# A hybrid decoder block on eight cores: inversion by columns in seven beats, its blocks loaded in pairs of chunks, and two groups of loads issued sooner

## Chip, cores and metric

The kernel runs on the 8 cores of one Trainium2 chip. The metric is the device time of the slowest core in microseconds, as the median of the runs. Every core computes the keys and values of the whole sequence for itself, and the output of two blocks of 128 rows of its own.

## What is computed

One layer over x of 1 x 2048 x 1024 in float32. After a normalisation, one projection feeds three mixers (a gated delta rule, a differential attention, a short gated convolution); their outputs are gated, merged and projected again. What the change touches is the delta rule. In every chunk and head it needs the inverse of a unit lower triangular matrix:

```python
lower = jnp.where(strict, jnp.einsum('bhncd,bhnsd->bhncs', k_beta, k) * decay, 0.0)
unit_lower = lower + jnp.eye(GDN_CHUNK, dtype=lower.dtype)
sol = lax.linalg.triangular_solve(unit_lower, rhs, left_side=True, lower=True, unit_diagonal=True)
...
def step(state, inp):
    u_c, w_c, qk_c, q_dec_c, k_dec_c, g_last_c = inp
    v_new = u_c - w_c @ state
    o_c = q_dec_c @ state + qk_c @ v_new
    state = state * g_last_c[..., None, None] + jnp.einsum('bhcd,bhce->bhde', k_dec_c, v_new)
    return state, o_c
```

and the attention, whose four heads take their keys one head after the other:

```python
s = jnp.einsum('bqhmd,bkhmd->bhmqk', q_blk, k).astype(jnp.float32)
```

The kernel works on 16 chunks of 128 rows (`TILES`) instead of 32 of 64. Matrices are multiplied as a high and a low part, in three products each (`mm3`), so every weight tile is first copied to its high part by ScalarE, and GpSimd (for a few tiles VectorE) then forms the low part.

## The kernel before

It is written by engine, with the order of the work written out by hand and joined by semaphores.

**Units and beats.** The whole-sequence projections are 16 units of 128 columns: keys and values of the delta rule (8 units, `k` and `v`), then keys and values of the attention (`K` and `V`). A unit is four blocks of 512 positions (`rb`), each 24 matmuls in `full_block`. The 32 blocks of the last 8 units are the beats (`BEATS`); beat n is unit `u`, block `rb`, and `rb` is 0 in beats 0, 4, 8 and so on. The first 16 beats are K beats. Beside the block, each beat carries a piece of the delta rule's chunks c = n - 2 (`GRAM_FROM`) and those just behind:

- SP loads `kT` and `dec` of chunk c + 1 (`load_gram`), stores `ktok` of chunk c - 1 and `low` of chunk c - 2, and in the first beat of a unit loads the weights of the next one (`load_wide`). `dec` has four buffers, so its load waits until the `low` of four chunks before has been stored; `kT` and `ktok_a` have two.
- TensorE computes the block, transposes `kT` of chunk c (L1130) and forms the products of the keys (`heads`, L1043) once `low` of chunk c - 2 exists, so that a bank is free.
- ScalarE copies the transposed keys to `ktok_a` (when the store of two chunks before has landed), takes the squares, the exponentials of `dec`, and in K beats copies the block to `stage`. In the second beat of a unit it copies the next unit's weights to their high part (`wide_high`).
- GpSimd adds the mask to `dec`, forms in K beats the low part `raw` from `stage`, and in the second beat of a unit the low part `w_r` of the next unit's weights (`wide_low`). TensorE's first block of that unit waits for it (`wf_lo`).
- VectorE makes `low` from the product and `dec` (`chunk_low`) and takes the block out of its bank (`take_block`).

**Inversion.** Diagonal blocks of 32 x 32 of `low` are inverted by VectorE, eight chunks at a time (`BATCH`): the 128 partitions hold 4 blocks x 8 chunks x 4 heads. `load_blocks` brings them from `low_all` to `inv_L` with four DMAs of 32 x 32 x 32, all at once. `inverse_rows` then goes row by row: row i of all columns is a multiply of the rows above (`inv_prod`) and a reduction. The even and the odd columns are two independent halves, so no pass waits for the one just before. The first inversion has its 31 rows spread over the beats 13 to 18, the second over 20 to 27 (`INV_FROM`, `INV_BEATS`, `inverse_groups`). ScalarE turns the result (`invert_turn`), and SP stores both forms to `diag` (`store_inverse`). The second starts when the first is stored, and its blocks are loaded when the first is done.

**Own blocks and chunks.** Behind the beats come 56 own units (`own_block`, numbered o), whose weights run through four slots: `load_own(o)` waits until own unit o - 3 is computed. Five of them stand ahead of the chunk loop. Each chunk loads `vT`, `kT_c`, `low`, `ktok` and four `Ts` pieces from `diag` (`load_chunk`). The queue has `load_own(4)`, `load_chunk(0)`, `load_own` of 5, 6 and 7, `load_chunk(1)`. The `Ts` loads wait for GpSimd to have zeroed the tiles. The last chunk's turn carries four own units (35 to 38).

**Attention.** Two items (own row blocks) per head; `scores` of an item start ahead of the turn that finishes the one before. Keys of a head are two DMAs of 1 MB into one of two buffers (`load_keys`); those of head 1 are issued behind the own loads of turn j = -1.

## Time and profile before

| | us |
|---|---|
| median of 3 runs | 863.18 |
| all runs | 863.38, 856.93, 863.18 |
| the profiled execution | 856.74 |
| its span on the slowest core (6) | 854.9 |
| spans of the cores 0 to 7 | 843.4, 850.7, 844.6, 849.4, 854.3, 847.2, 854.9, 844.2 |
| TensorE busy in the span | 809.3 (95%) |
| VectorE, GpSimd, ScalarE busy | 495.3 (58%), 360.5 (42%), 344.4 (40%) |
| beats | about 214 to 423 |
| first inversion on VectorE, second | 309 to 359, 367 to 410 |
| chunk loop | 438 to 658 |
| TensorE busy in 345 to 428 | 83.00 of 83.00 |

How to read it: the span runs from the first to the last instruction of core 6, and every time below counts from its start. The profiled execution's own time is 1.8 us longer than that span. An engine's busy time is the sum of its instructions; with TensorE busy 95% of the span, idle time of another engine tells nothing by itself. What tells something is where TensorE waits, and what released it. A name such as `kT` stands for all buffers of that name.

### The profile page before, as it was taken

The page shows a single profiled execution, that of the slowest core. Times are in us where ns is not written, and L with a number is a line of the kernel's source. Part 1 is how long each engine was busy: PE and PEld are TensorE (multiplying, and loading weights), DVE is VectorE, ACT ScalarE, POOL GpSimd, SP SyncE. Part 2 cuts the span into 40 slices and gives each one's busy share as a digit, 9 for nine tenths or more (in the row PEclk, how much of TensorE's full clock was granted, in tenths as well). Part 3 has the DMA queues.
Part 4 walks back from the last instruction along what each step waited for, and adds up shares of the span by engine and source line. Part 5 has one row for each costly group of instructions (what it writes and reads, how often), then busy time and mean ns, then how long its engine had stood idle before and what let it go on. Part 6 is the DMA issues. An engine that isn't in the chain of part 4 may idle for free.

```text
span 854.9 us, 13461 instructions; the slowest of 8 cores (843.4 to 854.9 us)
## 1 busy us (share of the span) xinstructions
PE 809.3 (95%) x5077; PEld 705.7 (83%) x5077; DVE 495.3 (58%) x910; ACT 344.4 (40%) x671; POOL 360.5 (42%) x221
## 2 busy tenths in 40 slices
PE   4999999999998989999989999999999699999997
PEld 3677888888887867888879999999999588989885
DVE  4893958655421249869563236464534466664883
ACT  5771212111455644400223342543234546556651
POOL 3781101111333424111356656665755646545610
PEclk9999999999999998999999999999999899999999
DMA  6521222223888998461486677866979856916971
GB/s 193 180 99 49 105 93 74 74 74 96 147 201 213 231 235 241 132 194 51 150 245 187 189 199 204 270 186 170 241 180 253 213 153 181 245 61 201 278 254 50
DMA packets 114192, 145.17 MB, mean 170 GB/s; under 512 B 32272, under 2 KB 80592, under 8 KB 110800
## 3 DMA queue, kind: packets, MB, share of 16 engines
q1 hardware_dynamic: 105984, 123.31, 52.1%
q10 hardware_dynamic: 8144, 21.01, 7.6%
q8 instruction: 41, 0.67, 0.3%
q14 instruction: 23, 0.19, 0.1%
HBM read 107.55 MB, written 36.73 MB: 169 GB/s over the span
## 4 chain that ended last, share of the span: by engine, by line
PE 73%; DMA 13%; DVE 7%; SPq 3%; issue 2%; ACT 2%; POOL 0%; DVEq 0%; ACTq 0%
PE bank L1037 18%; PE bank L1038 17%; PE bank L1039 17%; PE bank L1043 9%; DMA low_all<-dec 7%; DVE s_buf L1841 2%; DMA stage<-x_pieces 2%; DMA k_in<-k_parts 2%; PE bank L1289 2%; PE bank L1077 1%; DVE xT_lo L1841 1%; PE bank L1327 1%; PE bank L1312 1%; DVE inv_prod L1838 1%; PE bank L1264 1%
## 5 line engine op out<-in xcount | busy, mean ns | idle before, releaser
L917 POOL TENSOR_TENSOR w_r<-w_slot,w_r 128x1024 fp32r<-128x1024 f32 x68 | 170.4, 2506 | 223.1 <-ACT w_r L1430 220.4
L1037 PE MATMUL bank<-xT_hi,w_r 128*128 128x512 f32 x512 | 206.3, 403 | 11.4 <-DVE xT_lo L1841 9.7
L1038 PE MATMUL bank<-xT_lo,w_r 128*128 128x512 f32 x512 | 201.4, 393 | 0.0
L1039 PE MATMUL bank<-xT_hi,w_r 128*128 128x512 f32 x512 | 201.3, 393 | 0.0
L1430 ACT ACTIVATE w_r<-w_slot 128x1024 fp32r<-128x1024 f32 (+1 forms) x74 | 74.6, 1029 | 152.4 <-DMA w_slot<-w_full 79.8
L1037 PE MATMUL bank<-xo_hi,w_r 128*128 128x256 f32 (+1 forms) x448 | 132.2, 295 | 1.6 <-POOL w_r L917 1.6
L1038 PE MATMUL bank<-xo_lo,w_r 128*128 128x256 f32 (+1 forms) x448 | 127.1, 284 | 0.0
L1039 PE MATMUL bank<-xo_hi,w_r 128*128 128x256 f32 (+1 forms) x448 | 126.8, 283 | 0.0
L1037 PEld LDWEIGHTS bank<-xT_hi,w_r 128*128 128x128 f32 x512 | 97.8, 191 | 35.0 <-DVE xT_lo L1841 12.0
L1038 PEld LDWEIGHTS bank<-xT_lo,w_r 128*128 128x128 f32 x512 | 97.7, 191 | 20.5 <-issue 1.0
L1039 PEld LDWEIGHTS bank<-xT_hi,w_r 128*128 128x128 f32 x512 | 97.4, 190 | 20.9
L1037 PEld LDWEIGHTS bank<-xo_hi,w_r 128*128 128x128 f32 x448 | 85.4, 191 | 3.8 <-POOL w_r L917 2.0
L1038 PEld LDWEIGHTS bank<-xo_lo,w_r 128*128 128x128 f32 x448 | 85.4, 191 | 0.9 <-issue 0.5
L1039 PEld LDWEIGHTS bank<-xo_hi,w_r 128*128 128x128 f32 x448 | 85.3, 190 | 0.0
L1841 DVE SCALAR_TENSOR_TENSOR stage<-raw,vec,stage 128x2048 f32<-128x2048 f32 x24 | 66.6, 2777 | 0.9
L917 POOL TENSOR_TENSOR raw<-raw,stage 128x512 fp32r<-128x512 f32 x16 | 17.6, 1101 | 80.8 <-ACT stage L1430 80.8
L1838 DVE TENSOR_TENSOR inv_prod<-inv_Tt,inv_L 128x2 f32<-128x2 f32 (+45 forms) x122 | 44.2, 402 | 8.0 <-DMA inv_L<-low_all 7.9
L1838 DVE TENSOR_TENSOR state<-state_d,bank 128x512 f32<-128x512 f32 x14 | 9.6, 688 | 64.6 <-PE bank L1043 64.6
L917 POOL TENSOR_TENSOR pairM<-low,consts 128x512 f32<-128x512 f32 x16 | 21.0, 1311 | 61.3 <-DMA ktok<-ktok_all 61.3
L1841 DVE SCALAR_TENSOR_TENSOR xT_lo<-stage,vec,xT_hi 128x512 fp32r<-128x512 f32 x32 | 42.2, 1372 | 2.8 <-ACT xT_hi L1430 2.8
L1838 DVE TENSOR_TENSOR raw<-bank,rs_pre 128x512 f32<-128x512 f32 x36 | 23.8, 684 | 32.1 <-PE bank L1039 29.8
L2210 DVE CUSTOM_DVE_ANT_0 s_buf<-bank,alibi 128x512 f32<-128x512 f32 x48 | 30.9, 684 | 19.7 <-PE bank L1289 19.6
(229 smaller groups left out, 1432.5 us busy)
## 6 DMA issues: line engine op xcount, KB each, us to landing
w_slot<-w_own SPq DMA_DIRECT2D x56, 512.0 KB, 5.1
kv_saved<-stage ACTq DMA_DIRECT2D x8, 1024.0 KB, 4.1
k_in<-k_parts SPq DMA_DIRECT2D x8, 1024.0 KB, 10.0
w_slot<-w_full SPq DMA_DIRECT2D x14, 512.0 KB, 4.2
stage<-x_pieces SPq DMA_DIRECT2D x6, 1024.0 KB, 5.7
wb_raw<-w_branch SPq DMA_DIRECT2D x24, 256.0 KB, 4.6
kT<-kv_saved SPq DMA_DIRECT2D x16, 256.0 KB, 6.6
dec<-cum_rows SPq DMA_DIRECT2D x16, 256.0 KB, 5.6
```

Of the source, the lines that this page charges most:

```text
L917: return pool.tensor_tensor(out_, a, b, op)
L1037: pe.matmul(dst, lhs[0], rhs[0], start=first, stop=False)
L1038: pe.matmul(dst, lhs[0], rhs[1], start=False, stop=False)
L1039: return pe.matmul(dst, lhs[1], rhs[0], start=False, stop=last)
L1043: last = pe.matmul(dst[:, h * P:(h + 1) * P], lhs[:, h, :], rhs[:, h, :], start=True, stop=True)
L1077: last = pe.matmul(bank[AB_BANK + rb][0:4 * H, :], w_ab[:, k, :], x[:, k, rb * R:(rb + 1) * R], start=start, stop=stop)
L1264: last = pe.matmul(bank[2][0:HALF, h * HALF:(h + 1) * HALF], T11[:, h, :], Z2[:, h, :], start=True, stop=True)
L1289: last = pe.matmul(bank[n % SCORE_BANKS][:, 0:w], q_in[:, h, m, part, t * P:(t + 1) * P].bitcast(F32R), k_in[h % 2][:, m, g * R:g * R + w] ...
L1430: return act.activation(out_, in_, func, **kw)
L1838: return dve.tensor_tensor(out_, a, b, op)
L1841: return dve.scalar_tensor_tensor(out_, a, s, b, op0, op1)
L2210: dve.tensor_tensor_reduce(s_buf[p][:, m, g * R:g * R + w], bank[n % SCORE_BANKS][:, 0:w], alibi[t][:, g * R:g * R + w], 1.0, -3e38, ALU.a ...
```

## The change

Six edits, all of them of order, shape or place; the result stays the same.

1. `inverse_rows` goes by columns: with column j of the inverse complete, its product with column j of `inv_L` (read down the column, a step of 32 elements) is subtracted from all columns to the right. Two halves of the rows as before, two passes per half (a multiply and a subtract in place of a multiply and a reduction). `inverse_groups` spreads the 31 columns by their new cost.
2. The inversions run over the beats 14 to 19 and 21 to 27.
3. The blocks of the first eight chunks come in four groups (`load_block_pair`), each four DMAs of 8 x 32 x 32, in the SP beats 6, 8, 10 and 12, behind `load_gram` and ahead of the stores. Those of the second eight still come at once.
4. In SP's beat `load_gram` stands ahead of `load_wide`. The next unit's weights are made high and low in the third beat of a unit (`rb == 2`), not the second.
5. `load_chunk(0)` stands ahead of `load_own(4)`.
6. The two halves of the keys of head 1 are issued behind the loads that follow own units 37 and 38, in the last turn of the chunk loop; before, both stood behind the loads of turn j = -1.

```diff
--- before.py
+++ after.py
@@ -99,7 +99,8 @@
 DECS = 4
 BATCH = 8
 GRAM_FROM = 2
-INV_FROM, INV_BEATS = (13, 20), (6, 8)
+INV_FROM, INV_BEATS = (14, 21), (6, 7)
+PAIR = 2
 
 FIRST_OWNS = 5
 DVE_LOWS = (2, 4)
@@ -159,9 +160,9 @@
 
 def inverse_groups(groups):
 
-    cost = [0.4 + 2e-3 * i * i for i in range(SUB)]
-    whole, out, so_far = sum(cost[1:]), [[] for _ in range(groups)], 0.0
-    for i in range(1, SUB):
+    cost = [0.6 + 2e-3 * (SUB - 1 - i) * (i + 1) for i in range(SUB - 1)]
+    whole, out, so_far = sum(cost), [[] for _ in range(groups)], 0.0
+    for i in range(SUB - 1):
         out[min(groups - 1, int(so_far / whole * groups))].append(i)
         so_far += cost[i]
     return out
@@ -715,6 +716,15 @@
                 sp.wait_ge(C["low"], c + 1)
                 sp.dma_start(low_all[c].rearrange("h p r -> p h r"), dec[c % DECS][:, :, :]).then_inc(low_st[c % 2], 16)
 
+            def load_block_pair(c):
+
+                for n in range(2):
+                    sp.wait_ge(low_st[n], 16 * (c + PAIR) // 2)
+                for s in range(SUBS):
+                    at, first = slice(s * SUB, (s + 1) * SUB), (s * BATCH + c) * H
+                    sp.dma_start(inv_L[first:first + PAIR * H, :, :], low_all[c:c + PAIR, :, at, at].rearrange(
+                        "c h i j -> (c h) i j")).then_inc(C["inv_ld"], 16)
+
             def load_blocks(b):
 
                 for n in range(2):
@@ -740,13 +750,13 @@
             sp.wait_ge(cum_stored, 16)
             load_gram(0)
             for n, (u, rb) in enumerate(BEATS):
-                if rb == 0 and u + 1 < len(FULL):
-                    load_wide(WIDE.index(u + 1))
                 c = n - GRAM_FROM
                 if 0 < c + 1 < TILES:
                     load_gram(c + 1)
-                if c == BATCH + 2:
-                    load_blocks(0)
+                if rb == 0 and u + 1 < len(FULL):
+                    load_wide(WIDE.index(u + 1))
+                if PAIR + 2 <= c <= BATCH + 2 and (c - 2) % PAIR == 0:
+                    load_block_pair(c - 2 - PAIR)
                 if 0 <= c - 1 < TILES:
                     store_ktok(c - 1)
                 if 0 <= c - 2 < TILES:
@@ -792,8 +802,8 @@
                     sp.dma_start(Ts[p][at, :, at], diag[b, s, c % BATCH].rearrange("t h i j -> i (t h) j")
                                  ).then_inc(diag_ld[p], 16)
 
+            load_chunk(0)
             load_own(4)
-            load_chunk(0)
             for o in range(1, 4):
                 load_own(o + 4)
             load_chunk(1)
@@ -807,6 +817,10 @@
                     if c == TILES and o == CHUNK_OWNS[c][1]:
                         early_over(sp)
                         load_values(0)
+                    if c == TILES and o == CHUNK_OWNS[c][2]:
+                        load_keys(1, [0])
+                    if c == TILES and o == CHUNK_OWNS[c][3]:
+                        load_keys(1, [1])
                 if c + 2 < TILES:
                     load_chunk(c + 2)
                 if 2 <= c < 2 + OWN_TILES:
@@ -875,8 +889,6 @@
                 for o in att_owns(j):
                     store_own(o - 1)
                     load_own(o + 4)
-                if j == -1:
-                    load_keys(1)
                 h, t = j // OWN_TILES, j % OWN_TILES
                 if t == 0 and 0 <= h < H - 1:
 
@@ -956,7 +968,7 @@
                     part, high = raw[0][:, GDN_CONV - 1:][:, rb * R:(rb + 1) * R], stage[0][:, rb * R:(rb + 1) * R]
                     pool.wait_ge(staged, len(CONVS) + n + 1)
                     tt(part.bitcast(F32R), part, high, ALU.subtract).then_inc(k_low, 1)
-                if rb == 1 and u + 1 < len(FULL):
+                if rb == 2 and u + 1 < len(FULL):
                     wide_low(WIDE.index(u + 1))
             own_low(0)
             own_low(1)
@@ -1603,7 +1615,7 @@
                         last = f(dec[c % DECS][:, h, :], dec[c % DECS][:, h, :], ACT.Exp, scale=-1.0,
                                  bias=log_coef[:, c, h:h + 1])
                     last.then_inc(C["dec"], 1)
-                if rb == 1 and BEAT_UNIT < u < len(FULL) - 1:
+                if rb == 2 and BEAT_UNIT < u < len(FULL) - 1:
                     wide_high(WIDE.index(u + 1))
                 if n == INV_FROM[0] + INV_BEATS[0]:
                     invert_turn(0)
@@ -2010,22 +2022,24 @@
 
 
 
-                dve.wait_ge(C["inv_ld"], 16 * SUBS * (b + 1))
-                for i in rows:
-                    halves = [half for half in range(2) if half < i]
+                dve.wait_ge(C["inv_ld"], 16 * SUBS * (BATCH // PAIR + b))
+                for j in rows:
+                    rest = SUB - 1 - j
+                    halves = [half for half in range(2) if half <= j]
                     prods = {}
                     for half in halves:
-                        n = len(range(half, i, 2))
+                        n = len(range(half, j + 1, 2))
                         at = half * SUB * SUB // 2
-                        prods[half] = inv_prod[:, at:at + n * i].rearrange("p (c j) -> p c j", j=i)
+                        prods[half] = inv_prod[:, at:at + n * rest].rearrange("p (c i) -> p c i", i=rest)
                         dve.wait_ge(C["inv_step"], inv_last[half])
-                        inverse_step(half, tt(prods[half], inv_Tt[:, half:i:2, 0:i],
-                                              inv_L[:, i:i + 1, 0:i].to_broadcast([P, n, i]), ALU.mult))
+                        inverse_step(half, tt(prods[half], inv_Tt[:, half:j + 1:2, j:j + 1].to_broadcast([P, n, rest]),
+                                              inv_L[:, j + 1:SUB, j:j + 1].rearrange("p i o -> p o i").to_broadcast(
+                                                  [P, n, rest]), ALU.mult))
                     for half in halves:
                         dve.wait_ge(C["inv_step"], inv_last[half])
-                        inverse_step(half, dve.tensor_reduce(inv_Tt[:, half:i:2, i:i + 1], prods[half], AX.X, ALU.add,
-                                                             negate=True))
-                if rows and rows[-1] == SUB - 1:
+                        below = inv_Tt[:, half:j + 1:2, j + 1:SUB]
+                        inverse_step(half, tt(below, below, prods[half], ALU.subtract))
+                if rows and rows[-1] == SUB - 2:
                     dve.wait_ge(C["inv_step"], inv_ops[0])
                     dve.sem_inc(C["inv_done"], 1)
```

What the order of instructions shows of edits 3 and 4 on the SP queue, at beat 8 (`w_slot` are the weights for the unit of beat 12, `kT_102` that of chunk 7). Before:

```order
L716 DMA low_all<-dec_108 128x4x128
L619 DMA w_slot_76<-w_full 128x1024
L704 DMA kT_102<-kv_saved 128x4x128
L708 DMA dec_108<-cum_rows 128x512
L712 DMA ktok_all<-ktok_a_106 128x512
L716 DMA low_all<-dec_103 128x4x128
```

And with the change:

```order
L717 DMA low_all<-dec_108 128x4x128
L705 DMA kT_102<-kv_saved 128x4x128
L709 DMA dec_108<-cum_rows 128x512
L620 DMA w_slot_76<-w_full 128x1024
L725 DMA inv_L<-low_all 8x32x32 x4
L713 DMA ktok_all<-ktok_a_106 128x512
L717 DMA low_all<-dec_103 128x4x128
```

The weights moved behind `kT` and `dec`, and a group of four block loads now stands between `dec` and the two stores.

GpSimd in the beats 5 to 7 (`raw` is the low part of a K block, `w_r_86` the low part of the weights for beat 8, `dec` the mask's addition). Before:

```order
L917 TENSOR_TENSOR raw_92<-raw_92,stage_96 128x512
L917 TENSOR_TENSOR w_r_86<-w_slot_76,w_r_88 128x1024
L917 TENSOR_TENSOR dec_103<-dec_103,consts 128x512
L917 TENSOR_TENSOR raw_92<-raw_92,stage_96 128x512
L917 TENSOR_TENSOR dec_104<-dec_104,consts 128x512
```

And with the change:

```order
L929 TENSOR_TENSOR raw_92<-raw_92,stage_96 128x512
L929 TENSOR_TENSOR dec_103<-dec_103,consts 128x512
L929 TENSOR_TENSOR raw_92<-raw_92,stage_96 128x512
L929 TENSOR_TENSOR w_r_86<-w_slot_76,w_r_88 128x1024
L929 TENSOR_TENSOR dec_104<-dec_104,consts 128x512
```

The pass on the weights moved behind the mask of the next chunk and behind the `raw` pass of beat 6.

The SP queue at the end of the chunk loop (`k_in_177` are the keys of head 1, `v_in` the values, `w_slot` own weights). Before:

```order
L671 DMA w_slot_80<-w_own 128x1024
L683 DMA gates<-gate_st_115 128x256
L671 DMA w_slot_75<-w_own 128x1024
L683 DMA gates<-gate_st_116 128x256
L671 DMA w_slot_76<-w_own 128x1024
L683 DMA gates<-gate_st_117 128x256
L671 DMA w_slot_79<-w_own 128x1024
L693 DMA k_in_177<-k_parts 64x2x2048 x2
```

And with the change:

```order
L672 DMA w_slot_80<-w_own 128x1024
L694 DMA k_in_177<-k_parts 64x2x2048
L684 DMA gates<-gate_st_115 128x256
L672 DMA w_slot_75<-w_own 128x1024
L694 DMA k_in_177<-k_parts 64x2x2048
L684 DMA gates<-gate_st_116 128x256
L672 DMA w_slot_76<-w_own 128x1024
```

The two halves of the keys moved up by three and by two own weights; each own weight from `w_slot_75` on now has keys ahead of it in the queue.

## Rows read from the trace of the kernel before

**Rows 1.** Waits of TensorE, core 6: us in total, times, longest us

```profile
PE bank L1289 <- DMA k_in<-k_parts: 6.0, 1, 6.0
PE bank L1130 <- DMA kT<-kv_saved: 5.8, 4, 2.9
PE bank L1043 <- DVE dec L1838: 4.1, 2, 2.2
```

**Rows 2.** Timeline of TensorE in the beats: start us, us, instruction, count

```profile
254.65 0.60 PE L1130 MATMUL bank<-consts,kT 128*128 128x128 f32 x4
...
261.48 0.60 PE L1130 MATMUL bank<-consts,kT 128*128 128x128 f32 x4
...
262.72 0.47 PE L1037 MATMUL bank<-xT_hi,w_r 128*128 128x512 f32 x1
...
308.20 0.60 PE L1130 MATMUL bank<-consts,kT 128*128 128x128 f32 x4
...
345.08 0.60 PE L1130 MATMUL bank<-consts,kT 128*128 128x128 f32 x4
```

**Rows 3.** Busy time by stretch, instructions on `inv_prod` alone; last PEclk, DMA, GB/s

```profile
310.00:362.00 52.00, 37.10 (x122) 2.14 (x1) 0.93 0.68 188
362.00:412.00 50.00, 34.01 (x122) 1.65 (x1) 1.00 0.40 120
```

**Rows 4.** Groups of VectorE: line, output<-inputs, count, busy us, mean ns, idle before

```profile
L1838 DVE TENSOR_TENSOR inv_prod<-inv_Tt,inv_L 128x496 f32<-128x496 f32 x2 | 1.3, 658 | 0.0
L1838 DVE TENSOR_TENSOR raw<-bank,rs_pre 128x512 f32<-128x512 f32 x36 | 23.8, 684 | 32.1 <-PE bank L1039 29.8
```

**Rows 5.** Waits of the SP queue in 225 to 310 us

```profile
SPq L210 <- DMA low_all<-dec: 43.5, 8, 8.2
```

**Rows 6.** Line L1430 of ScalarE: count, ns min/median/max, first and last start

```profile
L1430 ACT ACTIVATE inv_prod<-inv_Tt x2: 2132/2136/2140, 358.7 to 410.3; 128x1024 f32<-128x1024 f32 x2
```

**Rows 7.** Timelines of ScalarE and of GpSimd, beats 5 and 6

```profile
252.19 1.04 ACT L1430 ACTIVATE w_r<-w_slot 128x1024 fp32r<-128x1024 f32 x1
...
257.48 0.60 ACT L1430 ACTIVATE ktok_a<-bank 128x512 f32<-128x512 f32 x1 [3.73 <-DMA ktok_all<-ktok_a]
...
254.88 2.38 POOL L917 TENSOR_TENSOR w_r<-w_slot,w_r 128x1024 fp32r<-128x1024 f32 x1
...
261.52 1.09 POOL L917 TENSOR_TENSOR raw<-raw,stage 128x512 fp32r<-128x512 f32 x1 [3.02 <-ACT stage L1430]
```

**Rows 8.** Timeline of the SP queue: block loads, and four `Ts` loads

```profile
302.97 6.03 SPq L725 DMA_DIRECT2D inv_L<-low_all  x4
...
605.31 1.81 SPq L792 DMA_DIRECT2D Ts<-diag  x4
```

**Rows 9.** Timelines of ScalarE, SP and TensorE around the first chunk

```profile
431.79 1.06 ACT L1430 ACTIVATE w_r<-w_slot 128x1024 fp32r<-128x1024 f32 x1 [2.12 <-DMA w_slot<-w_own]
...
433.11 2.65 SPq L671 DMA_DIRECT2D w_slot<-w_own  x3
...
441.58 1.16 PE L1043 MATMUL bank<-Z,Ts 128*128 128x128 f32 x8 [2.00 <-ACT Z L1430]
```

**Rows 10.** Timelines of SP, ScalarE and TensorE at the start of the attention

```profile
658.55 0.33 SPq L671 DMA_DIRECT2D w_slot<-w_own  x1
...
662.96 1.06 ACT L1430 ACTIVATE w_r<-w_slot 128x1024 fp32r<-128x1024 f32 x1 [1.71 <-DMA w_slot<-w_own]
...
665.05 1.06 ACT L1430 ACTIVATE v_rows<-bank 128x512 f32<-128x512 f32 x2
...
667.03 1.04 PE L1301 MATMUL bank<-consts,v_in 128*128 128x128 f32 x8
...
667.60 1.24 SPq L693 DMA_DIRECT2D k_in<-k_parts  x2
...
682.62 2.04 PE L1289 MATMUL bank<-k_in,q_in 128*128 128x512 f32 x4 [6.01 <-DMA k_in<-k_parts]
```

**Rows 11.** Busy time of all engines in one stretch; last granted clock, DMA share, GB/s

```profile
660.00:690.00 30.00, 23.34 (x158) 20.73 (x157) 17.24 (x44) 15.44 (x20) 17.70 (x10) 0.89 0.72 194
```

## Prediction

> **What bounds the kernel now.** I read the per-core spans first, then the waits of TensorE, then the timeline of each place with a wait, then the queue that issues the loads (SP). All times are of core 6, the slowest, in the profiled execution: span 854.9 us, 856.74 us with what lies around it.
>
> TensorE is the bound (its busy share stands in the table above), so only its waits and its clock can give anything back. The waits that this change can touch are three: 6.0 us once on the keys of the second head, 5.8 us in four waits on `kT`, 4.1 us in two waits on `dec`, that is on VectorE [rows 1]. The last two lie in the beats. An undisturbed beat lasts 6.83 us (transposes of one chunk to those of the next), and the next projection block starts 1.24 us after the transposes [rows 2]. From chunk 11 to chunk 15 TensorE needed 36.88 us where four undisturbed beats are 27.3 us [rows 2]: 9.6 us are lost there, 4.1 us as waits on `dec`, the rest as waits on `kT` and at a lower clock behind them. Why: in the first inversion VectorE spends 37.1 us on the inversion alone over six beats, 6.2 us each [rows 3], and beside them two passes of 512 columns of 0.68 us [rows 4] and small ones, 1.7 us in all: 7.9 us in a beat of 6.83.
>
> The second limit in the beats is SP's loop. Eight times it waits for a store of `low` to land, 43.5 us in 225 to 310 us, up to 8.2 us [rows 5], and only then issues the next `dec`, `ktok` store, `low` store and `kT`. Whatever SP issues in between delays the next beat's loads.
>
> **Part 1, inversion by columns.** There are 122 passes per inversion before and after. By rows they work on 20,832 elements (twice the sum of i squared), by columns on 10,912 (twice the sum of (j+1)(31-j)). The second inversion, where nothing disturbs it, took 34.01 us [rows 3], and the largest pass, 496 elements, 658 ns [rows 4]. The two give a fixed 0.08 us per pass and 1.17 ns per element, so 9.6 + 12.7 = 22.4 us after. Over six beats that is 3.7 us, with the other 1.7 us 5.4 us, under a beat. The 9.6 us should come back: **-9.6 us**. Bounds: 0 (VectorE still too slow) and -9.6.
>
> The new multiplies read `inv_L` down a column, a step of 32 elements. No VectorE pass with such a large operand stands in the trace; the nearest is ScalarE's copy of `inv_Tt` with the same step, 2.13 us [rows 6] where its copy of 1024 elements in a row takes 1.04 us [rows 7]. If VectorE paid as much, 5,456 elements would cost 6.4 us more: 28.8 us, 4.8 us over each of six beats and 6.5 us with the rest of the beat, still under 6.83. The Trainium skill, "SBUF — State Buffer", section on the DMA port swizzle, says that fp32 is read free of charge only up to a step of four elements, and each new 16-byte line costs. ScalarE's rows agree with it. Its price leaves the sum as it is, but if both operands of every pass paid (35 us, 7.5 us a beat with the rest), VectorE would be the bound again; that is a rival below.
>
> The second inversion runs where TensorE has no wait at all (the table above, 345 to 428 us), so its 12 us are worth nothing.
>
> **Part 2, the low half of the weights one beat later.** GpSimd's `w_r` pass and ScalarE's copy ahead of it move from the second to the third beat of a unit. GpSimd now does it behind its `raw` pass of that beat, and that waits for ScalarE's `stage` copy, now behind the weight copy. On core 6 the `raw` pass of the third beat started at 261.52 [rows 7]. Add 1.04 us (the weight copy, now ahead of `stage`), 1.09 us (the `raw` pass itself) and 2.38 us (`w_r`) [rows 7]: ready at 266.0. TensorE starts the next unit at 262.72 [rows 2], so it would wait 3.3 us. ScalarE had itself waited 3.73 us for a `ktok` store [rows 7]; without that, its `ktok_a` copy would have come 0.6 us behind the transposes, 2.2 us sooner, and the wait is 1.1 us. So each of three units (beats 8, 12, 16) costs 1.1 to 3.3 us, 3.3 to 9.9 us in all. I take the first at 3 and the others near 1.1, less what overlaps a wait on `kT`: **+4 us**.
>
> **Part 3, blocks in pairs of chunks.** The four loads of `inv_L` were issued once, in 6.03 us [rows 8]. Now there are four groups of four with a quarter of the runs each, at beats 6, 8, 10 and 12, ahead of the `ktok` and `low` stores. A group of the same size and run length, the four `Ts` loads, takes 1.81 us [rows 8]. Three groups come sooner than anything came before, and SP is the loop that is late: by chunk 8 the stores and `kT` loads are 3.6 us later (or 7 us if a congested queue doubles it), and at beat 12 1.8 us stand for 6.03. ScalarE waits for the `ktok` stores, the weights of part 2 wait for ScalarE. Later than the 9.6 us of part 1 it can be hidden; ahead of it, it is paid. Bounds 0 to 7, taken **+3 us**.
>
> **Part 4, `kT` ahead of the weight load.** The 512 KB of weights no longer stand in front of one `kT` in four. Of the 5.8 us on `kT` this can take all but what part 3 adds; the waits right behind a weight load were half of it: **-2 us** (0 to -5.8).
>
> **Part 5, first chunk's loads before `load_own(4)`.** ScalarE's copy of that weight began at 431.79 as it landed [rows 9]; issued behind the chunk's eight loads it lands 3 to 4 us later, and VectorE and TensorE want it at 435. That is a new wait of 0 to 3.4 us. Against it, the next three weights were issued at 433.11, because the `Ts` loads stood between, and held ScalarE so that TensorE waited 2.00 us for `Z` [rows 9]; that goes. **0 us** (-2.8 to +3.4).
>
> **Part 6, keys of the second head sooner.** They were issued at 667.60, and TensorE waited 6.01 us until 682.62 [rows 10]. Now one half follows the own weight before that of 658.55 and the other half that of 658.55 [rows 10], 9 us sooner or more, and they are in time. The granted clock was 0.89 over 660 to 690 us [rows 11], 3.3 us of full rate, about half of it under the wait: 1.5 us more come back. What they push back: the weight load of 658.55 was copied at 662.96, already late by 1.71 us [rows 10]. Behind 1 MB of keys (2 MB took the 15 us of the row, shared with others; some 4 us per MB) it lands near 667. ScalarE works in order, so its copy of the first values (`v_rows`, 665.05 [rows 10]) slips to about 669, and TensorE's second transposes of values, at 667.03 [rows 10], need it: +2.5 us. **-5 us** (-7.5 to 0). The Trainium skill, "DMA: Bandwidth & Descriptors", section on queues and completion order, says that one issuing engine's descriptors are consumed in ring order on each DMA engine. By it the 2.5 us are due; if the loads were served side by side, they would not be and the part gives -7.5. The landings so far (4.4 us for that 512 KB load, no keys ahead) decide neither.
>
> **Sum.** -9.6 + 4 + 3 - 2 + 0 - 5 = -9.6 us: 856.74 - 9.6 = 847 us, 1.1% faster. The runs shown are 856.93, 863.18 and 863.38, so the profiled one sits at their low end; on the median the same gain gives 853.6. I take the middle, that is 860 us for the kernel before and **850 us** for the change; the rivals below stand on the same 860.
>
> **Rivals.**
> *A, queue and weights eat the gain (slower).* Place: beats 6 to 16. If a group of four block loads takes over 3 us of SP's time while the stores of `low` keep taking up to 8.2 us, SP's loop stays above 6.83 us a beat and TensorE follows it. Then part 2 costs 9.9, part 3 its 7 and 3 more for the last group, part 4 nothing back, part 5 2, and part 6 only half: -9.6 + 9.9 + 10 + 2 - 2.5 = +9.8: 870. For it: SP's 43.5 us [rows 5]. Against: from beat 12 on, SP has issued no more than before. 0.10.
> *B, most of the gain is taken back (no difference).* Part 2 at 6, part 3 at 4, part 4 at -1, part 6 at -3: -9.6 + 6 + 4 - 1 - 3 = -3.6: 856. For it: the 3.3 us already computed on core 6. 0.33.
> *C, the added waits overlap.* The waits for weights fall into those for `kT`, and the keys push nothing back: -9.6 + 3.3 + 0 - 4 - 7.5 = -17.8: 842. For it: the 3.73 us that ScalarE waited on core 6 can be shorter on others. 0.14.
> *D, columns are no faster.* If both operands of every pass pay for the step, VectorE needs 7.5 us in a beat of 6.83, and 2.7 of the 9.6 us stay lost: -6.9 + 4 + 3 - 2 - 5 = -6.9 at best, and with VectorE late for every `low` and so for SP's loop about 0: 857 between the two. That the change doesn't do what it says is this case. 0.06.
> The forecast has 0.37.
>
> **The numbers.** A measurement of this kernel tells about 1% from nothing. Faster by over 1% (below 851.4): all of C, most of the forecast, a little of B and D: 0.14 + 0.27 + 0.07 = 0.48. Slower by over 1%: A, 0.10. The rest 0.42. The range 841 to 862 leaves out A and the low half of C, and takes in B, D and the bounds of parts 3, 5 and 6 one at a time.
>
> **What would show it.** Right: no wait on `dec` on TensorE, an inversion of 22 to 24 us, no wait on `k_in` at head two; short waits of `w_r` (GpSimd) at beats 8, 12 and 16; an SP `inv_L` group of about 1.8 us; a wait at the second transposes of values. Wrong: chunk 11 to 15 still over 33 us; pair groups of 3 us and more; or no wait on weights at all, which would mean that ScalarE's chain is shorter than I added up.

## The result, and the profile after

The change makes the kernel slower: 879.0 us (median of 3 runs, 876.4 to 879.3) against 863.2 us (median of 3, 856.9 to 863.4), a ratio of 1.020 with a 95% interval of 1.012 to 1.027. The prediction was 850 us, in a range of 841 to 862 us. It was wrong in its sign. A run in which the cores of one half of the chip have a lower granted clock takes longer: here the two such runs (911.4 us after, 893.3 us before) are left out, while in the experiments below, where on two of the three chips most runs were so, medians are over all runs.

The times of a core's stages say where it went. Each stage runs from the first TensorE instruction of one landmark in the timeline to that of the next; the numbers are means over the eight cores of the two profiled executions, in us:

| stage | before | after | difference |
|---|---|---|---|
| start to the transposes of chunk 6 | 268.3 | 270.3 | +2.0 |
| chunk 6 to chunk 11 | 35.7 | 41.7 | +6.1 |
| chunk 11 to chunk 15 | 38.4 | 34.4 | -4.0 |
| chunk 15 to the last projection matmul (the values' beats) | 77.3 | 83.7 | +6.4 |
| to the first product of `Z` and `Ts` | 18.3 | 21.6 | +3.3 |
| to the first product of keys and queries | 217.0 | 215.4 | -1.6 |
| to the first matmul of the output projection | 126.6 | 132.7 | +6.1 |
| to the last matmul | 61.1 | 61.7 | +0.6 |

The differences add up to 18.9 us, where the forecast was -9.6. Up to chunk 15 they are +4.1 us, where its terms had -4.6; in the values' beats +6.4, where it had no term; around the first chunk +1.7 for 0; behind the first keys product +6.1 for -5. The 4 us that the beats give back between chunks 11 and 15 look like a part of the -9.6 us that carried the prediction, but are not shown to be: the experiments below give 38.3 and 37.4 us there with the columns alone, and 35.4 us with the later weights and no columns. The values' beats, which the prediction held to be free of any wait, and the two stages with re-ordered loads lose the rest.

The waits of TensorE in the kernel after, core 6 (us in total, times, longest us), which answer to [rows 1]; one of 11.5 us on `xT_lo`, at the start of the kernel and there before as well (9.7 us), stands above them in the view:

```profile
PE bank L1049 <- POOL w_r L929: 5.5, 4, 1.8
PE bank L1313 <- ACT v_rows L1442: 5.2, 1, 5.2
PE bank L1324 <- DVE s_buf L1853: 4.6, 4, 3.6
PE bank L1055 <- DVE dec L1850: 4.4, 3, 1.7
PE bank L1049 <- DVE q_raw L1850: 3.6, 1, 3.6
PE bank L1142 <- ACT bank L1442: 2.8, 2, 2.5
```

The waits on `k_in` and on `kT`, 11.8 us together [rows 1], are gone on this core, as intended. Waits on `w_r`, `v_rows`, `s_buf`, `q_raw` and `bank`, short or absent before, stand in their place with 21.7 us, and `dec` is no better: 4.4 us for 4.1.

**The inversion.** The kernel after, core 0, instructions on `inv_prod` alone in the stretch of the second inversion (stretch, its us, VectorE and ScalarE busy us with counts, granted clock, DMA share, GB/s); it answers to the second row of [rows 3]:

```profile
362.00:412.00 50.00, 26.46 (x122) 2.10 (x1) 0.93 0.41 131
```

26.5 us where rows took 34.0, so the columns are 7.5 us faster, not the 11.6 us forecast (in the first inversion 30.6 us for 37.6, the mean of the eight cores). Two neighbours from the timeline of VectorE on the same core show why:

```profile
390.11 0.70 DVE L1850 TENSOR_TENSOR inv_prod<-inv_Tt,inv_L 128x128 f32<-128x128 f32 x2
390.73 0.48 DVE L1850 TENSOR_TENSOR inv_Tt<-inv_Tt,inv_prod 128x128 f32<-128x128 f32 x2
```

Two multiplies of 128 elements took 0.62 us from start to start, the two subtractions of the same size 0.40 us (the next instruction started at 391.13). A multiply of 128 elements by rows, in the kernel before, also took 0.20 us from start to start. So the multiply of the columns costs 0.11 us more per 128 elements, 0.86 ns each, over 5,456 elements 4.7 us: 22.4 + 4.7 = 27.1 us, close to the 26.5. It reads `inv_L` with a step of 32 and spreads one element of `inv_Tt` over the row; that the step is what costs is likely, but no run separates the two. The Trainium skill, "SBUF — State Buffer", section on the DMA port swizzle, has large fp32 steps pay; the trace agrees in sign, and the price is below the 6.4 us that ScalarE's copy had suggested.

**The values' beats.** All of core 0 of the kernel after. The timeline of VectorE (start us, us, instruction, idle us before it and its releaser):

```profile
375.29 0.91 DVE L2016 MEMSET inv_Tt<- 128x1024 f32 x1 [11.54 <-DMA diag<-inv_prod]
```

The timeline of ScalarE:

```profile
394.30 1.06 ACT L1442 ACTIVATE w_r<-w_slot 128x1024 fp32r<-128x1024 f32 x1 [24.29 <-DVE stage L1850]
```

The timeline of GpSimd:

```profile
395.44 4.35 POOL L929 TENSOR_TENSOR w_r<-w_slot,w_r 128x1024 fp32r<-128x1024 f32 x1 [22.96 <-ACT w_r L1442]
```

The timeline of TensorE:

```profile
399.85 0.79 PE L1049 MATMUL bank<-xT_hi,w_r 128*128 128x512 f32 x1 [4.19 <-POOL w_r L929]
400.44 0.63 PE L1050 MATMUL bank<-xT_lo,w_r 128*128 128x512 f32 x1
...
405.13 0.63 PE L1049 MATMUL bank<-xT_hi,w_r 128*128 128x512 f32 x1
405.56 0.44 PE L1050 MATMUL bank<-xT_lo,w_r 128*128 128x512 f32 x1
```

Read from the top: VectorE stood for 11.5 us at the first instruction of the second inversion, since the result of the first had not yet been stored, and the evictions of the values' blocks stand behind that instruction. ScalarE, which stores those blocks, waited 24.3 us for one of them, and the copy of the next weights, now in the third beat, stood behind that store. GpSimd's pass came last and took 4.35 us. TensorE waited 4.2 us, and then its matmuls started 0.43 us apart where they are 0.23 us apart at full clock. From 399.85 to 405.56 us thirteen of them cost 0.20 us too much each, 2.6 us. The granted clock is 0.83 in the stretch, by the busy times of the engines (TensorE, its loads, VectorE, ScalarE, GpSimd; then clock, DMA share, GB/s):

```profile
390.00:410.00 20.00, 15.81 (x58) 12.45 (x58) 16.80 (x69) 3.16 (x2) 4.35 (x1) 0.83 0.23 89
```

**Chunks 6 to 11.** The timeline of SP, core 4 of the kernel after:

```profile
266.84 2.68 SPq L725 DMA_DIRECT2D inv_L<-low_all  x4
269.56 2.89 SPq L713 DMA_DIRECT2D ktok_all<-ktok_a  x1
...
272.97 0.56 SPq L705 DMA_DIRECT2D kT<-kv_saved  x1
281.71 0.34 SPq L709 DMA_DIRECT2D dec<-cum_rows  x1
282.09 0.47 SPq L713 DMA_DIRECT2D ktok_all<-ktok_a  x1
```

The timeline of ScalarE, same core:

```profile
277.49 0.60 ACT L1442 ACTIVATE ktok_a<-bank 128x512 f32<-128x512 f32 x1 [4.85 <-DMA ktok_all<-ktok_a]
...
289.09 0.60 ACT L1442 ACTIVATE ktok_a<-bank 128x512 f32<-128x512 f32 x1 [7.63 <-DMA ktok_all<-ktok_a]
```

This group of block loads, the second of the four, took 2.7 us to issue, the `ktok` store behind it 2.9 us more, and ScalarE waited 4.9 and then 7.6 us for `ktok` stores.

**The first chunk.** [rows 9] has the same place before. The timeline of SP, core 6 of the kernel after:

```profile
432.23 4.49 SPq L802 DMA_DIRECT2D Ts<-diag  x4
436.76 5.00 SPq L672 DMA_DIRECT2D w_slot<-w_own  x4
```

The timeline of ScalarE, same core:

```profile
442.18 1.06 ACT L1442 ACTIVATE w_r<-w_slot 128x1024 fp32r<-128x1024 f32 x1 [6.61 <-DMA w_slot<-w_own]
```

The timeline of TensorE, same core:

```profile
444.99 0.35 PE L1049 MATMUL bank<-xo_hi,w_r 128*128 128x256 f32 x1 [3.58 <-DVE q_raw L1850]
```

The weight that went behind the chunk's loads was copied at 442.18, and the product that follows waited 3.6 us.

**The keys.** These answer to [rows 10]. The timeline of SP, core 6 of the kernel after:

```profile
663.08 0.59 SPq L694 DMA_DIRECT2D k_in<-k_parts  x1
...
666.39 0.33 SPq L672 DMA_DIRECT2D w_slot<-w_own  x1
666.76 0.65 SPq L694 DMA_DIRECT2D k_in<-k_parts  x1
```

The timeline of ScalarE, same core:

```profile
677.39 1.06 ACT L1442 ACTIVATE w_r<-w_slot 128x1024 fp32r<-128x1024 f32 x1 [6.16 <-DMA w_slot<-w_own]
```

The timeline of TensorE, same core:

```profile
680.20 1.94 PE L1313 MATMUL bank<-consts,v_in 128*128 128x128 f32 x8 [5.20 <-ACT v_rows L1442]
...
702.21 3.83 PE L1324 MATMUL bank<-consts,s_buf 128*128 128x128 f32 x16 [3.60 <-DVE s_buf L1853]
```

The weight load between the two halves took 11.0 us from issue to copy where it had taken 4.4 us [rows 10]. ScalarE stood 6.2 us at it, the values' copy came late behind it, and TensorE waited 5.2 us (3.5 to 7.0 us on the eight cores), then 3.6 us on a score buffer one head further.

That last wait is 3.6 us on all eight cores, and it has its own cause. The timelines of VectorE and of GpSimd, core 6 of the kernel after:

```profile
697.71 4.44 DVE L1853 SCALAR_TENSOR_TENSOR s_buf<-s_buf,att_small 128x2048 f32<-128x2048 f32 x1 [0.54 <-POOL s_buf L1026]
...
697.64 6.72 POOL L929 TENSOR_TENSOR w_r<-w_slot,w_r 128x1024 fp32r<-128x1024 f32 x2
```

The same pass of VectorE in the kernel before, core 6:

```profile
685.51 2.34 DVE L1841 SCALAR_TENSOR_TENSOR s_buf<-s_buf,att_small 128x2048 f32<-128x2048 f32 x1
```

It began 0.07 us behind a GpSimd pass on a weight, which takes 2.4 us by itself, and lasted 2.1 us longer than before, where that GpSimd pass (682.41, 2.38 us) was over when it began.

### The profile page after: what moved, and what is told of

Its sections match the earlier page's. It is cut to its first block, busy times and chain, and to the rows that moved or that the text cites. A ratio compares the mean times of both kernels' runs of the same rounds, so it can differ in the third digit from the quotient of the medians.

```text
span 877.2 us, 13475 instructions; the slowest of 8 cores (859.2 to 877.2 us)
## 1 busy us (share of the span) xinstructions
PE 815.9 (93%) x5077; PEld 709.5 (81%) x5077; DVE 483.7 (55%) x910; ACT 345.2 (39%) x671; POOL 371.6 (42%) x221
## 4 chain that ended last, share of the span: by engine, by line
PE 64%; DMA 15%; DVE 9%; SPq 4%; ACT 3%; issue 2%; POOL 2%; DVEq 0%; ACTq 0%; POOLq 0%
PE bank L1049 15%; PE bank L1050 14%; PE bank L1051 14%; PE bank L1055 9%; DMA low_all<-dec 8%; DVE s_buf L1853 2%; DMA w_slot<-w_own 2%; DMA stage<-x_pieces 2%; DMA ktok_all<-ktok_a 2%; POOL w_r L929 1%; DVE xT_lo L1853 1%; PE bank L1301 1%; PE bank L1324 1%; PE bank L1089 1%; PE bank L1339 1%
## 5 line engine op out<-in xcount | busy, mean ns | idle before, releaser
L929 POOL TENSOR_TENSOR w_r<-w_slot,w_r 128x1024 fp32r<-128x1024 f32 x68 | 178.2, 2620 | 234.4 <-ACT w_r L1442 231.9
L1050 PE MATMUL bank<-xo_lo,w_r 128*128 128x256 f32 (+1 forms) x448 | 127.5, 285 | 0.0
L929 POOL TENSOR_TENSOR raw<-raw,stage 128x512 fp32r<-128x512 f32 x16 | 19.4, 1212 | 94.1 <-ACT stage L1442 94.1
L929 POOL TENSOR_TENSOR x_acc<-x_acc,x_sq 128x512 f32<-128x512 f32 x24 | 37.6, 1568 | 5.5 <-ACT x_sq L1442 2.1
L1442 ACT ACTIVATE v_new<-bank 128x512 f32<-128x512 f32 x15 | 9.0, 597 | 78.1 <-PE bank L1055 78.1
## 6 DMA issues: line engine op xcount, KB each, us to landing
k_in<-k_parts SPq DMA_DIRECT2D x8, 1024.0 KB, 11.6
```

Source lines behind the costliest of these rows:

```text
L929: return pool.tensor_tensor(out_, a, b, op)
L1050: pe.matmul(dst, lhs[0], rhs[1], start=False, stop=False)
L1442: return act.activation(out_, in_, func, **kw)
```

## The experiments

They ran on three chips, with the kernel before beside them (medians 868.7 to 873.4 us). On two of these, cores 0 to 3 had a lower granted clock (0.95 to 0.98) with every kernel, so stage times are means of cores 4 to 7 (0.97 to 0.99), unless it says otherwise; on the third, where the runs from the pairs behind the stores to part 4 alone were made, all cores had 0.95 to 0.97. The kernel before was not profiled on these chips. In the profiled execution shown above it had 74.8 us from chunk 6 to 15 on cores 4 to 7, 77.3 us in the values' beats, 18.3 us to the first `Z` product, 126.5 us behind the first keys product. Each number comes from one execution; in kernels that share a stage's code it differs by up to 3.5 us (chunk 6 to 15: 76.7 us in the change, 73.2 and 76.7 us in two kernels with the same code there), so a smaller difference in one stage counts only where both halves of the chip show it. Where no ratio with an interval is given, the runs did not give one, and medians with their ranges stand instead.

**Columns alone, seven beats.** The kernel before with the new row loop and

```diff
-INV_FROM, INV_BEATS = (13, 20), (6, 8)
+INV_FROM, INV_BEATS = (14, 21), (6, 7)
```

> The kernel before with the inversion by columns alone, in the change's beats (14 to 19 and 21 to 27); block loads, weights, chunk loads and keys as before. In the traces of before and after (cores 0, 2, 4, 6) the stretch from chunk 11 to chunk 15 is 4.8 us shorter, and that from chunk 15 to the end of the projection 6.3 us longer, with one wait of up to 4.2 us on w_r. Theory 1: the columns give the 4.8 us, and the w_r wait needs the weight pass in the third beat, so it is absent here: about 4 to 5 us faster than before (0.995), no w_r wait over 1 us in 345 to 430 us. Theory 2: the second inversion, which starts 11.5 us later because the result of the first is stored one beat later, makes the loss by itself: the stretch to the end of the projection is 83 us as in the change (77.3 before), and the kernel is 0 to 2 us slower than before.

870.1 us (9 runs, 868.0 to 932.3), before 870.1 (7 runs, 868.2 to 874.5). No w_r wait, 77.3 us in the values' beats, as theory 1 had it; but chunk 6 to 15 took 74.8 us, not a microsecond less than before. Both theories missed: the columns alone are worth nothing. Here the inversion starts one beat later, and TensorE still waited on `dec` (4.9 us between chunks 11 and 15, the mean of the eight cores; 5.3 before). Core 4 shows what VectorE did ahead of the first of these waits, at 316.32. The timelines of SP, ScalarE and VectorE:

```profile
299.85 6.33 SPq L725 DMA_DIRECT2D inv_L<-low_all  x4
306.23 3.64 SPq L712 DMA_DIRECT2D ktok_all<-ktok_a  x1
...
312.04 0.60 ACT L1430 ACTIVATE ktok_a<-bank 128x512 f32<-128x512 f32 x1 [9.13 <-DMA ktok_all<-ktok_a]
...
314.24 0.16 DVE L1841 SCALAR_TENSOR_TENSOR log_coef<-tab_lnss,tab_cumlnb 128x4 f32<-128x4 f32 x1 [9.45 <-ACT tab_lnss L1430]
...
317.03 0.91 DVE L2004 MEMSET inv_Tt<- 128x1024 f32 x1 [0.16 <-issue]
```

VectorE had no pass of the inversion before 317.03. It stood idle for 9.5 us for ScalarE, ScalarE for 9.1 us for a `ktok` store, and that store stood in the SP queue behind the block loads. A wait on `dec` is thus no sign that VectorE is busy.

**Columns alone, the old beats.** The same without the line above.

> As the run with columns alone, but in the beats of the kernel before (13 to 18 and 20 to 27). Theory 1: the same time as the run with seven beats within 2 us, about 0.995 of before. Theory 2 (the beats make the loss): 4 us or more faster than the run with seven beats, and the second inversion starts 6 us or more sooner in it. In both the inversion takes about 26.5 us of VectorE where it was 34 to 37 us.

872.6 us (6 runs, 870.2 to 895.6) against 870.1: no gain. Chunk 6 to 15 took 73.9 us. The waits of TensorE on core 6:

```profile
PE bank L1130 <- DMA kT<-kv_saved: 3.3, 1, 3.3
PE bank L1037 <- DVE wb_lo L1838: 2.7, 3, 1.4
PE bank L1043 <- DVE dec L1838: 2.5, 2, 1.3
```

The waits on `dec` are 2.5 us here (between chunks 11 and 15 4.5 us as the mean of the eight cores, 5.3 before), and one of 3.3 us on `kT` stands at chunk 12, right behind the issue of all block loads (5.4 us of SP's time on core 4, with 3.1 us for the `ktok` store behind it). VectorE itself stands there too, at its first multiply, for the blocks, with `low` of the chunk queued behind: 3.7 us here and 3.9 us in the kernel before, the mean of the eight cores. The timeline of VectorE, core 6 of the kernel before:

```profile
313.39 0.16 DVE L1838 TENSOR_TENSOR inv_prod<-inv_Tt,inv_L 128x1 f32<-128x1 f32 x1 [3.05 <-DMA inv_L<-low_all]
```

The SP queue is late in the same beats as VectorE. Speeding up one of the two shows the other.

**The change with the weights back in the second beat** (part 2 undone):

```diff
-                if rb == 2 and u + 1 < len(FULL):
+                if rb == 1 and u + 1 < len(FULL):
```

and the same in ScalarE's line.

> The changed kernel with the weight passes back in the second beat of a unit (part 2 undone). Theory 1 (part 2 makes both the w_r wait in the values' beats and most of the loss between chunks 6 and 11): 9 to 12 us faster than the changed kernel, 1.005 to 1.01 of before, no w_r wait over 1 us. Theory 2 (the block loads in pairs make the loss between chunks 6 and 11, part 2 only the 6 us in the values' beats): 6 us faster than the changed kernel, chunk 6 to 11 still 38 us or more on cores 0 to 6 where before had 34 to 39. Theory 3 (the later second inversion makes the loss in the values' beats): chunk 15 to the end of the projection is still 83 us.

887.6 us (5 runs, 879.0 to 939.7) against 870.1, so it is no faster than the change. The values' beats are back at 77.8 us, which refutes theory 3; but chunk 6 to 11 takes 42.7 us and chunk 6 to 15 80.1 us, the longest of all. What part 2 loses in the values' beats it gives to the keys' beats when the pairs are there. (VectorE stood 8 to 13 us ahead of the second inversion here as well; with the weights in the second beat that cost next to nothing.) Theory 2 had the place right and the sum wrong.

**The change with parts 5 and 6 undone:** `load_own(4)` ahead of `load_chunk(0)`, and the two lines

```diff
+                if j == -1:
+                    load_keys(1)
```

at their old place.

> The changed kernel with parts 5 and 6 undone: the own weight ahead of the first chunk's loads, and both halves of the second head's keys at their old place. Theory 1 (both parts lose: from the end of the projection to the first Z by Ts product 2.2 us more in the change, from the first keys product to the output projection 5 us more): 6 to 8 us faster than the changed kernel, 1.011 to 1.013 of before; the wait on k_in of 6 us is back, the waits on v_rows (5.2 us) and on q_raw (3.6 us) gone. Theory 2 (these stages are longer because they begin at another time or another clock): within 2 us of the changed kernel.

882.5 us (6 runs, 873.1 to 902.6) against 870.1. By stages theory 1 holds: 17.2 us to the first `Z` product (21.8 in the change), 127.0 us behind the first keys product (133.2), the 6 us wait on `k_in` back and the waits on `v_rows` and `q_raw` gone. The whole time scattered by more than the 6 to 8 us in question.

**That kernel with part 3 undone too** (blocks of eight chunks at once):

```diff
-                if PAIR + 2 <= c <= BATCH + 2 and (c - 2) % PAIR == 0:
-                    load_block_pair(c - 2 - PAIR)
+                if c == BATCH + 2:
+                    load_blocks(0)
```

> The changed kernel with parts 5 and 6 undone, and part 3 undone too: all blocks of the first eight chunks are loaded at once, as before. What is left is the inversion by columns, the weight passes in the third beat and kT ahead of the weight load. Compared with the kernel that has parts 5 and 6 undone (chunk 6 to 15 on the undisturbed cores 4 to 7: 72.8 to 74.0 us; chunk 15 to the end of the projection 83 to 86 us). Theory 1 (the block loads in pairs lengthen chunk 6 to 11, by 4 us): chunk 6 to 11 is 4 us shorter, but the block loads at once give part of it back in chunk 11 to 15, as in the runs with columns alone (35 to 39 us). Theory 2 (part 2 lengthens chunk 6 to 11): still 38 us or more from chunk 6 to 11. In both the values' beats stay 6 us longer than 77.3 us.

876.6 us (4 runs, 874.8 to 878.1) against 868.7 (7 runs, 867.7 to 898.6). Chunk 6 to 11 took 40.3 us and chunk 6 to 15 75.4 us, against 40.9 and 73.2 with pairs. That is theory 2, but cores 0 to 3, at equal clocks, say theory 1: 37.6 and 72.5 us without the pairs, 41.1 and 75.9 us with them. What the pairs cost with the weights in the third beat stays open between -2 and +3.5 us. The values' beats take 84.9 us, without any pairs.

**Columns and pairs alone,** in the beats of before:

```diff
+                if PAIR + 2 <= c <= BATCH + 2 and (c - 2) % PAIR == 0:
+                    load_block_pair(c - 2 - PAIR)
```

> The kernel before with two parts of the change: the inversion by columns (in the beats of before) and the block loads in pairs of chunks. Weight passes, load order, chunk loads and keys are as before. Columns alone left waits on kT of 2 to 4.8 us right behind the block loads, whose four issues took SP 5.4 us. Theory 1 (the two parts need each other: with the loads in pairs the wait on kT at chunk 12 goes): chunk 11 to 15 takes 28 to 33 us, chunk 6 to 11 2 us more than before, the kernel is 2 to 4 us faster than before. Theory 2 (the loads in pairs cost chunk 6 to 11 what they give later): no difference from before within 2 us. No loss in the values' beats (77.3 us).

872.4 us (6 runs, 870.3 to 876.7) against 868.7. Chunk 6 to 11 took 41.9 us (36.5 with columns alone), chunk 6 to 15 77.9 us (73.9). With the weights in the second beat the pairs cost 4 us there, on cores 0 to 3 as well (76.7 us for 73.0), and theory 1 is refuted; theory 2 was still too kind.

**Parts 2 and 5 alone** on the kernel before, inversion by rows:

```diff
-            load_own(4)
             load_chunk(0)
+            load_own(4)
```

and `rb == 2` in both weight lines.

> The kernel before with part 2 (weight passes in the third beat) and part 5 (first chunk's loads ahead of the own weight) alone; the inversion is by rows as before. They act in different stages, so each is read by its stage. Part 2, values' beats: if it is the pass behind ScalarE's stores of a values' block that VectorE holds up (theory 1), the loss is there with the inversion by rows as well, since that one keeps VectorE busier: chunk 15 to the end of the projection 81 us or more with a wait on w_r over 1 us. If it takes the late start of the second inversion as well (theory 2), it stays at 77.3 to 79 us. Part 5, end of the projection to the first Z by Ts product: theory 1 (it costs) 20 to 23 us where before had 17 to 20; theory 2 (the stage was longer for what came before it) 17 to 20. Whole: theory 1 8 to 10 us slower, 1.01; theory 2 0 to 3 us slower.

875.9 us (5 runs, 872.8 to 928.8) against 868.7. Part 2: start to chunk 6 2.5 us longer, chunk 6 to 15 2.0 us shorter (72.8; all of it behind chunk 11, with 35.4 us for 38.9, and 35.6 us on cores 0 to 3), the values' beats 81.6 us, with waits on w_r, up to 3.5 us there. Theory 1: the loss is there without columns. Part 5: 22.0 us to the first `Z` product, but then 2.2 us less up to the scores; net +1.5 us.

**Keys one own weight sooner,** on the kernel before:

```diff
                 for o in att_owns(j):
+                    if j == -1 and o == att_owns(j)[-1]:
+                        load_keys(1)
```

> The kernel before with one edit: both halves of the second head's keys are issued one own weight sooner, between the last two own weights ahead of the first scores, 4.9 us earlier. In the change they went ahead of a weight that was needed at once: it was issued at 666.39 and landed at 677.39, and TensorE waited 5.2 us on v_rows and 3.6 us on s_buf behind it. Here the weight behind the keys is that of 667.23, which ScalarE copied only at 679.89. Theory 1 (only what stands right behind the keys loses): the wait on k_in falls from 6.0 to about 1 us, no wait on v_rows appears, the stage from the first keys product to the output projection is 122 to 124 us (126.6 before), the kernel 3 to 5 us faster. Theory 2 (the keys land late because the queues are full, wherever they are issued): the wait on k_in stays above 3 us, less than 2 us faster.

868.0 us (6 runs, 862.1 to 940.3) against 868.7 (7 runs). The stage takes 124.9 us, 1.6 us less; on cores 0 to 3 it takes 124.5 us, where the seven other kernels of this chip with the keys at their old place or ahead of a needed weight took 127 us or more. The wait on `k_in` is 0 to 3.5 us on the eight cores (5.5 to 6.0 before), and there is none on `v_rows` over 0.3 us. But where it is 0 (cores 2 and 4) TensorE waits 3.6 us on `s_buf`, where it is 0.3 us (core 0) 3.4 us, and where it is 2.0 to 2.7 us (cores 1, 3 and 5) 1.0 to 1.7 us. Between the two theories: the keys land later than I had reckoned, and VectorE's pass on the score buffer, 4.4 us here on seven cores as in the change, takes back most of what they give.

**Pairs behind the stores:** the kernel with columns and pairs, with the group's call moved down:

```diff
                 if 0 <= c - 2 < TILES:
                     store_low(c - 2)
+                if PAIR + 2 <= c <= BATCH + 2 and (c - 2) % PAIR == 0:
+                    load_block_pair(c - 2 - PAIR)
```

> As the run with columns and pairs (weights in the second beat, load order of before), but each group of four block loads is issued behind the ktok and low stores of its beat instead of ahead of them. With the groups ahead, chunk 6 to 11 took 41.9 us as the mean of cores 4 to 7 where columns alone took 36.5 us (2 of the 3 early groups fall in it). Theory 1 (place in SP's queue: the ktok store behind a group is late, and ScalarE waits for it): chunk 6 to 11 falls to 36 to 38 us, chunk 6 to 15 to 73 to 75 us (77.9 with the groups ahead), the kernel equals before within 2 us. Theory 2 (the traffic of the short runs itself slows the queues): chunk 6 to 11 stays at 40 us or more.

Ratio to before 0.9988, interval 0.995 to 1.003. Chunk 6 to 11 37.6 us, chunk 6 to 15 75.5 us. Cores 0 to 3, whose clock was about the same in both kernels, say it too: 37.8 us for 40.2. Theory 1: the place in the queue made the loss, not the traffic. ScalarE's waits in 255 to 312 us on core 5 (us, times, longest), with the groups ahead of the stores:

```profile
ACT ktok_a L1440 <- DMA ktok_all<-ktok_a: 29.1, 7, 9.1
```

The same view with the groups behind the stores:

```profile
ACT ktok_a L1440 <- DMA ktok_all<-ktok_a: 14.7, 3, 5.9
ACT ktok_a L1440 <- PE bank L1140: 13.8, 5, 3.9
```

Seven beats held by the `ktok` store become three, and in five ScalarE waits for TensorE, as it should. This core shows it most clearly but one: as the mean of the eight cores the waits on the store go from 22.5 to 15.2 us (22.0 in the kernel before). Chunk 11 to 15 takes 38.0 us, within 1 us of before: VectorE still waits 3.9 us there for the last group, which is issued in the same beat as all blocks were.

**Columns and keys:** the inversion by columns in the old beats, and the keys as in the run above.

> The two edits that cost nothing in their stages, on the kernel before: the inversion by columns in the old beats, and both halves of the second head's keys one own weight sooner. Alone they gave chunk 6 to 15 0.9 us shorter and the stage behind the first keys product 1.6 us shorter (means of cores 4 to 7). Theory 1 (they add): 2 to 3 us faster than before, 0.997. Theory 2 (either is noise): no difference. In no case more than 5 us faster.

868.9 us (8 runs) against 873.4 (29 runs), ratio 0.993, interval 0.990 to 0.996: faster than before by 0.7%, a little more than theory 1 had. The keys' share is seen in its stage (125.7 us on cores 4 to 7, 124.1 on 0 to 3; two kernels of this chip with the keys at their old place had 126.8 to 127.5).

**The change mended:** parts 1, 3 and 4 as in the change, part 5 undone, the keys one weight sooner, and

```diff
-                if rb == 2 and u + 1 < len(FULL):
+                if rb == (2 if n < K_BEATS else 1) and u + 1 < len(FULL):
```

> The changed kernel with its three losing places mended: the weight passes stay in the third beat for the keys' beats, but go back to the second for the values' beats; the own weight is again ahead of the first chunk's loads; the keys are issued one own weight sooner than before, not two and three. By the stages (cores 4 to 7, with parts 5 and 6 undone): up to chunk 6 3.7 us more than before, chunk 6 to 15 1.6 us less, values' beats 77.3 us, the stage behind the first keys product 1.6 us less. Theory 1 (stages add): within 1 to 2 us of before. Theory 2 (the third-beat passes only pay while they stay there, and the return in between costs a wait at the changeover): the values' beats stay above 79 us, 2 to 5 us slower than before.

Ratio 1.0008, interval 0.997 to 1.005: theory 1's whole time lies in it, and most of theory 2's. It does say that the three losing places together carry the 2% of the change. On cores 0 to 3 the values' beats took 78.5 us; on 4 to 7, which in this execution had the lower clock of 0.95, 84.1 us, with waits on w_r of up to 3.6 us on cores 4 and 5, where VectorE stood 16 us ahead of the second inversion, and none on the other two. So the changeover is not free everywhere, as theory 2 had it.

**`kT` ahead of the weight load alone** (part 4):

```diff
-                if rb == 0 and u + 1 < len(FULL):
-                    load_wide(WIDE.index(u + 1))
                 c = n - GRAM_FROM
                 if 0 < c + 1 < TILES:
                     load_gram(c + 1)
+                if rb == 0 and u + 1 < len(FULL):
+                    load_wide(WIDE.index(u + 1))
```

> The kernel before with part 4 alone: kT and dec of the next chunk are issued ahead of the unit's 512 KB weight load. Theory 1 (as predicted: a wait on kT right behind a weight load goes): chunk 6 to 15 1 to 2 us shorter than before (74.8 us, mean of cores 4 to 7). Theory 2 (the wait of dec's issue for a low store now stands ahead of the weight load too, so that the weight comes late and ScalarE's copy of it in the second beat holds up the stage copy behind it): a wait on w_r, or chunk 6 to 15 and the start up to chunk 6 together 1 to 3 us longer. With the pairs, weights in the second beat and this order chunk 6 to 15 took 80.1 us, without this order 77.9 us.

Ratio 0.9995, interval 0.997 to 1.002: no gain and no loss in the whole. Chunk 6 to 15 took 79.0 us on cores 4 to 7 and 76.2 us on 0 to 3, in any case no less than before (the two other kernels of this chip with the old order had 74 to 76 us); the waits on `kT` between chunks 6 and 15 are 5.7 us, the mean of the eight cores, and were about 3 us in the profile before and in those two kernels. Theory 1 falls; theory 2 has the stage for it and the whole time against it.

**The change, parts 5 and 6 undone, with the old beats,** `(13, 20), (6, 8)`:

> The changed kernel with parts 5 and 6 undone and the inversions in the beats of the kernel before (13 to 18 and 20 to 27). In the changed kernel VectorE stood for 10 to 14 us at the first memset of the second inversion until the results of the first were stored, with the evictions of the values' blocks queued behind it; ScalarE's copy of a values' weight, in the third beat, waited 23 to 24 us for such an eviction. With one beat more between the two inversions that wait was 2.5 to 2.9 us (before, and before with part 2). Theory 1 (the values' beats lose by this wait together with part 2): the wait falls under 4 us and chunk 15 to the end of the projection takes 77 to 80 us where it took 83 to 86. Theory 2 (the weight pass in the third beat alone is enough, as with the inversion by rows, where the stage took 81 us): still 81 us or more.

874.1 us (4 runs, 872.6 to 882.9) against 869.2 (7 runs). The wait at the memset is 1.7 to 4.7 us, the values' beats take 81.1 us (78.6 to 85.7), 3 us less than with seven beats and the same as with part 2 alone. On cores 0 to 3 they take 80.6 us for 84.6. The late start is worth 3 to 4 us; theory 1 was too large, theory 2 right about the rest.

**The same change (seven beats) without the passes of the second inversion:**

```diff
-                for j in rows:
+                for j in (rows if b == 0 else []):
```

> The changed kernel with parts 5 and 6 undone, and without the 120 multiply and subtract passes of the second inversion (the inverses of chunks 8 to 15 are left out); its two memsets with their wait for the store of the first result stay. Theory 1 (the wait at the memset makes the loss): chunk 15 to the end of the projection is still 81 us or more, with a wait on w_r. Theory 2 (VectorE's passes in the values' beats make it): 77 to 78 us and no w_r wait over 1 us. Both in part: VectorE catches up at once behind the memset, so that one weight is late and not two, 79 to 81 us.

872.7 us (4 runs) against 869.2, ratio 1.010 with an interval of 0.986 to 1.034, which says nothing; the stage does. On core 4 the wait at the memset is still there:

```profile
381.32 0.91 DVE L2014 MEMSET inv_Tt<- 128x1024 f32 x1 [12.31 <-DMA diag<-inv_prod]
```

and yet the values' beats take 77.7 us, and no wait on w_r in them is over 0.7 us on any core. My theory 1 falls: a VectorE that stands for 12 us is harmless if it can catch up at once. With the run before it this splits the loss: the 26 us of passes cost about 4 us without the long wait, the long wait costs nothing without the passes and about 3 us on top of them.

## Why the prediction was wrong

**What bounds the kernel.** TensorE's waits were read rightly, and the SP queue was named as the second limit. The step that failed is the next one, that the 9.6 us lost between chunks 11 and 15 "should come back". They were charged to VectorE alone because two waits name `dec`. With VectorE 7 to 8 us faster the time did not move (ratio of medians 1.000 and 1.003): at chunk 12 the block loads hold SP, and with it ScalarE and VectorE, which stands idle there. Two more steps failed by more than 5 us: the values' beats had no term (+6.4 us), and part 6 had -5 us for +6.

**What VectorE's passes waited for.** "The second inversion, where nothing disturbs it", and a price per element leave out GpSimd. The timelines of GpSimd and VectorE, core 6 of the kernel before:

```profile
320.14 2.40 POOL L917 TENSOR_TENSOR w_r<-w_slot,w_r 128x1024 fp32r<-128x1024 f32 x1
...
320.07 2.57 DVE L1838 TENSOR_TENSOR inv_prod<-inv_Tt,inv_L 128x91 f32<-128x91 f32 x2
```

Two multiplies of 91 and 78 elements took 2.6 us beside a GpSimd pass; two of the same size in the second inversion took 0.3 us. In the kernels before, after and with columns in seven beats, 131 passes of the inversions lasted over 1 us, and every one ran beside a GpSimd pass; of the nearly 5,000 passes that ran beside none, none took over 0.66 us. About 12 to 14 of the 30 to 38 us of a first inversion lie beside GpSimd's passes. That part does not shrink with the number of elements, and no run took it apart, so how much of the loss between chunks 12 and 15 it holds stays open.

**Part 1 (-9.6 us): measured 0,** within what one execution can tell. 22 to 24 us forecast for the inversion, 26.5 us measured, which is the smaller error. Rival D, columns no faster, is refuted, but its result came by another way. In the change chunk 11 to 15 takes 34.4 us, which the prediction's own test ("still over 33 us") calls wrong, and `dec` waits stayed.

**Part 2 (+4 us): right where it was looked for, wrong where it was not.** The waits on w_r up to chunk 15 are there, 1.3 to 6.1 us a core in the change. In the keys' beats the part costs 2.5 us ahead of chunk 6 and gives back 2.0 behind it, which had no term. The prediction applied it to "each of three units (beats 8, 12, 16)" and stopped there, since ScalarE's line moves with the same edit in the values' beats, and no wait stood there. There it costs 4.3 us alone and 6 to 8 us with the seven beats. "Runs where TensorE has no wait at all" was taken as slack of the whole stage; it was slack of a certain length: the w_r pass had one beat to spare, and that beat was what the change took away.

**Part 3 (+3 us): 4 us with the weights in the second beat, open between -2 and +3.5 with them in the third.** A group took 1.5 to 4.0 us of SP's time, 2.1 as the mean of the four groups on eight cores, near the 1.8 us forecast. The mechanism named (stores behind the groups, ScalarE behind the stores) is the one that the run with the groups behind the stores shows. The price may depend on part 2, which a sum of terms does not hold.

**Part 4 (-2 us): 0 in the whole time, and alone no shorter waits on `kT` but longer ones (5.7 us for about 3).** In the change the wait on `kT` went, and waits of the same size on `bank` (2.8 us on core 6) and `w_r` took its place.

**Part 5 (0 us): about +2.** The two effects were right, the new wait 3.6 us at its upper bound of 3.4 and the wait on `Z` gone (0.2 us); but the 2.0 us of core 6 were the largest of the eight cores, whose mean is 1.0. The later landing was taken at 3 to 4 us, and was 4.4 us once the 6.0 us by which this core was late are taken off (431.79 in [rows 9], 442.18 after).

**Part 6 (-5 us): +6.** Half of the mechanism was right: the wait on `k_in` gone, one at the second transposes of values. That all of the 6.0 us come back was wrong: VectorE's score buffer was the runner-up, and in the runs with the keys one weight sooner, where nothing else is late, 3.2 to 3.6 us of wait on `s_buf` stand wherever `k_in` has none. So by these waits about 2.4 us could be had (an estimate), and the price was mis-sized too. The weight load behind the keys was taken at 8.4 us to land and took 11.0; the wait at the values was 5.2 us for 2.5; and the clock, counted only as given back, fell further. The busy times of core 6 of the kernel after, over 675 to 705 us, with the clock third from the end:

```profile
675.00:705.00 30.00, 20.56 (x118) 17.39 (x118) 15.76 (x37) 15.92 (x22) 17.95 (x9) 0.83 0.51 152
```

It is 0.83 with the new waits, where it had been 0.89 under the old wait [rows 11]. The wait of 3.6 us on `s_buf` had no term; 2.1 us of it are the time that VectorE's pass took longer beside GpSimd's. The Trainium skill, "DMA: Bandwidth & Descriptors", section on queues and completion order, has descriptors of one issuer taken in ring order on each engine. By it the weight's descriptors start behind those of the keys issued before it, and the trace agrees with that order: 11.0 us against 4.4.

**The rivals.** A, slower, was the only one with the right sign, and had the lowest but one of the chances (0.10) because each term was put at the middle of its bounds and only one at its far end. Its place, beats 6 to 16, made 4 us of the 18.9. It has no loss in the values' beats and half of the gain from the keys; these two stages made 12.5 us.

**What stays open.** Why the pairs and the third-beat weights help each other in the keys' beats (80.1 us without part 2, 73.2 to 76.7 with it) was measured and not taken apart, nor was why the later weights shorten chunk 11 to 15. The 0.7% of the best kernel is settled by its interval; how much of it is the columns' is not, since alone they gave nothing that could be measured.

## What to carry to other kernels

When two engines or queues are late in the same beats, the wait of the critical engine names the one that came last, not the only one; price a speed-up, or a wait that is to go, by what the runner-up would allow. An edit that is one condition in a loop acts in every stage that the loop runs through: list them all, and count in each how many beats of slack the moved instruction keeps, above all where it goes behind a wait that grows under another part of the same change. A large load issued early in a queue is paid by the small one behind it; put it ahead of the first load with slack, not ahead of the first that is possible.

## What the runs showed of the hardware that I had not expected

VectorE's multiply with one operand of step 32 and one spread element cost 0.86 ns more per element than a subtraction, or a multiply along rows, of equal size (0.31 and 0.20 us for 128 elements). A VectorE pass that began just behind a GpSimd pass of 2.4 us took about that much longer: 2.4 us for a multiply of 78 elements that takes 0.2 us, 4.44 us for the 2.34 us of the score pass. GpSimd's pass of 128x1024 took 4.35 us beside VectorE's inversion and 2.38 us in the keys' beats [rows 7]; the 2 us between them are about half of the 4.2 us wait in the values' beats. A wait of 4.2 us was followed by thirteen matmuls 0.43 us apart, about 2.6 us more, so this wait cost TensorE more than half as much again.
